# Expert rows fetched by index, in place of dense products over all experts

**Profile.** The page is one execution under the profiler, slowest core; times in us unless marked ns, Lnnn a source line. Parts: engine busy times, 40 slices in busy tenths (PEclk is TensorE's granted clock), DMA queues, the critical chain, the costliest instruction groups (busy, mean ns, idle before and its releaser), DMA issues. The chain is left out here.

```text
span 3934.4 us, 65506 instructions
## 1 busy us (share of the span) xinstructions
PE 3768.6 (96%) x25498; PEld 3347.1 (85%) x25498; DVE 2425.1 (62%) x3549; ACT 1685.7 (43%) x2273; POOL 150.4 (4%) x234
## 2 busy tenths in 40 slices
PE   8999799999999999999999999999999889998999
PEld 8974599987788888888888888898998779898889
DVE  5599755459677755556555555554695754565454
ACT  4464444342444444444444444433444433343453
POOL 0002000000000000000000000000000000000000
PEclk9999899999999999999999999999998889999999
DMA  6544355454666677667777776466343015543345
GB/s 225 179 151 141 96 170 161 129 177 147 217 220 219 222 249 240 208 205 269 239 238 238 238 239 208 149 182 202 116 128 113 2 57 171 171 136 130 116 124 166
DMA packets 190117, 687.09 MB, mean 175 GB/s; under 512 B 26680, under 2 KB 29240, under 8 KB 187328
## 3 DMA queue, kind: packets, MB, share of 16 engines
q1 hardware_dynamic: 172912, 609.37, 49.9%
q0 software_dynamic: 16960, 74.46, 5.1%
q10 hardware_dynamic: 16, 0.02, 0.0%
HBM read 641.80 MB, written 41.96 MB: 174 GB/s over the span
## 5 line engine op out<-in xcount | busy, mean ns | idle before, releaser
L2701 DVE TENSOR_TENSOR dense_weights_trailing<-weight_ring,dense_weights_leading 128x1024 fp32r<-128x1024 f32 x512 | 626.8, 1225 | 543.2 <-ACT dense_weights_leading L2595 542.7
L2595 ACT ACTIVATE dense_weights_leading<-weight_ring 128x1024 fp32r<-128x1024 f32 x512 | 542.4, 1060 | 761.7 <-PE dense_banks L2538 350.7
L392 DVE TENSOR_TENSOR held_trailing<-weight_ring,held_leading 128x1024 fp32r<-128x1024 f32 x440 | 536.5, 1225 | 465.4 <-ACT held_leading L387 462.6
L387 ACT ACTIVATE held_leading<-weight_ring 128x1024 fp32r<-128x1024 f32 x440 | 464.3, 1058 | 766.0 <-PE lin_in_acc L558 240.2
L2510 PE MATMUL dense_banks<-pe_parts,dense_weights_leading 128*128 128x512 f32 x2048 | 729.4, 402 | 2.0 <-DVE dense_weights_trailing L2701 2.0
L2538 PE MATMUL dense_banks<-dense_weights_leading,dense_act_parts 128*128 128x512 f32 x2048 | 630.6, 389 | 2.6 <-DVE dense_weights_trailing L2701 2.6
L2510 PE MATMUL dense_banks<-pe_parts,dense_weights_trailing 128*128 128x256 f32 x2048 | 553.2, 280 | 0.0
L2538 PEld LDWEIGHTS dense_banks<-dense_weights_leading,dense_act_parts 128*128 128x128 f32 x2048 | 384.3, 188 | 82.8 <-DVE dense_weights_trailing L2701 3.0
L2510 PEld LDWEIGHTS dense_banks<-pe_parts,dense_weights_leading 128*128 128x128 f32 x2048 | 378.0, 188 | 79.9 <-DVE dense_weights_trailing L2701 2.2
L2538 PE MATMUL dense_banks<-dense_weights_trailing,dense_act_parts 128*128 128x512 f32 x1024 | 398.3, 389 | 0.0
L2510 PEld LDWEIGHTS dense_banks<-pe_parts,dense_weights_trailing 128*128 128x128 f32 x2048 | 387.4, 189 | 10.7
(11 more groups left out here) (737 smaller groups left out, 6796.7 us busy)
## 6 DMA issues: line engine op xcount, KB each, us to landing
weight_ring<-in_w_up SPq DMA_DIRECT2D x256, 512.0 KB, 4.3
weight_ring<-in_w_down SPq DMA_DIRECT2D x256, 512.0 KB, 4.3
weight_ring<-in_w_in SPq DMA_DIRECT2D x176, 512.0 KB, 3.6
weight_ring<-in_w_out SPq DMA_DIRECT2D x112, 512.0 KB, 4.2
weight_ring<-in_w_att SPq DMA_DIRECT2D x64, 512.0 KB, 3.6
weight_ring<-in_w_gate SPq DMA_DIRECT2D x40, 512.0 KB, 3.6
weight_ring<-in_w_key SPq DMA_DIRECT2D x32, 512.0 KB, 3.7
weight_ring<-in_w_value SPq DMA_DIRECT2D x32, 512.0 KB, 3.6
```

What stands on the lines that cost most here:

```text
L387: self.nc.scalar.activation(leading, x, ACT.Copy).then_inc(self.led, 1)
L392: return self.nc.vector.tensor_tensor(trailing, x, leading.bitcast(F32), ALU.subtract)
L2595: nc.scalar.activation(ring.leading[:, b], ring.ring[:, b], ACT.Copy).then_inc(split_led, 1)
L2701: v.tensor_tensor(ring.trailing[:, b], ring.ring[:, b], ring.leading[:, b].bitcast(F32), ALU.subtract).then_inc(signal, 1)
```

**Old kernel.**

- median of 2 runs: 3932.2 us (3930.06 to 3934.35)
- profiled execution: 3934.35 us, span 3934.4 us
- TensorE, VectorE, ScalarE, GpSimd busy: 96%, 62%, 43%, 4% of the span
- moved: 687.09 MB, mean 175 GB/s
- mean granted TensorE clock: 0.975

**Reference program.**

```python
s1, i1 = lax.top_k(s[..., 0, :], PEER_TOPK)
s2, i2 = lax.top_k(s[..., 1, :], PEER_TOPK)
...
top_s, pos = lax.top_k(cand_s, PEER_TOPK)
idx = jnp.take_along_axis(cand_i, pos, axis=-1)
g = jax.nn.softmax(top_s, axis=-1)
...
u = jnp.take(u_tab, it, axis=0)
act = jax.nn.gelu(jnp.einsum("td,tkd->tk", xt, u))
v = jnp.take(v_tab, it, axis=0)
return jnp.einsum("tk,tkd->td", gt * act, v)
```

**Change tried.**

`dense_experts` goes, and `gathered_experts` comes. The tables are passed as they are, and the jobs `up` and `down` leave the ring.

- Tokens come to lie on partitions: h, scaled by the norm's gain, is turned on TensorE into `hn` (two token tiles of 128 x 2048).
- The stage works in 16 groups: two token tiles of eight heads. A group has 16 picks per token. For one pick of all 128 tokens of a tile, one indirect transfer from GpSimd fetches 128 rows of 2048 numbers, each partition the row that its own index names, into one of eight slots.
- A u row is multiplied by the norm's scale and by `hn`, and summed to one number per token, in one VectorE instruction. ScalarE applies the curve per group; VectorE multiplies by the weights.
- For a v row, ScalarE puts the 128 coefficients on the diagonal of a 128 x 128 tile (`spread`), and TensorE multiplies it with the row tile in four matmuls of 512 columns, in plain f32, collecting a token tile's 128 picks in four banks.
- The stream is u0, u1, then v0, u2, v1, u3 and so on to v14, v15. A transfer waits until the row eight places before it has been used: by VectorE if it is a u row (`dotted`), by TensorE if it is a v row (`added`).
- The choice is cut into eight units, each of two heads of one token tile. Unit 0 comes first; VectorE makes the others ahead of u groups 1, 2, 4, 6, 8, 10 and 12. Every second u group waits for the next unit's indices.
- The memory products have one accumulator of two banks, and TensorE's turns stand one ahead of each of the v groups 5 to 12. The memory features no longer take x's room, so x is neither stored nor fetched back.

```diff
-    ("peer_q", 2, 8), ("memk2", 1, 8), ("memv2", 1, 8), ("memk3", 1, 8), ("memv3", 1, 8), ("up", 32, 8), ("down", 32, 8),
+    ("peer_q", 2, 8), ("memk2", 1, 8), ("memv2", 1, 8), ("memk3", 1, 8), ("memv3", 1, 8), 
...
+    UNITS = 8
+    HEADS = 2
...
+        counted(v.tensor_reduce(first[:], hit_a, AX.X, ALU.add))
+        dve.wait_ge(step, at_col)
+        then(v.tensor_reduce(second[:], hit_b, AX.X, ALU.add))
+        then(v.scalar_tensor_tensor(out=first[:], in0=first[:], scalar=float(PEER_KEYS), in1=second[:], op0=ALU.mult, op1=ALU.add))
+        mine = slice((u % 4) * H * TOPK, (u % 4 + 1) * H * TOPK)
+        v.tensor_copy(self.index[:, u // 4, mine], first[:]).then_inc(self.picked, 1)
...
+def gathered_experts(k, ring, scale, query, keys, mem, here):
...
+    groups, per, slots, spreads = TILES * PEER_HEADS, TOPK, ROW_SLOTS, 8
+    stream = [(0, "u"), (1, "u")] + [x for g in range(groups) for x in ((g, "v"), (g + 2, "u")) if x[0] < groups]
...
+            @block.gpsimd
+            def _(pool):
+                for n, (g, kind, j) in enumerate(items):
+                    if j == 0:
+                        if kind == "u" and g % 2 == 0:
+                            pool.wait_ge(choice.picked, g // 2 + 1)
+                        stored = {(8, "v"): 0, (11, "u"): 1, (14, "u"): 2, (14, "v"): 3}.get((g, kind))
+                        if stored is not None:
+                            memory.store(pool, stored)
+                    if n >= slots:
+                        g0, kind0, j0 = items[n - slots]
+
+                        pool.wait_ge(dotted if kind0 == "u" else added, g0 * per + j0 + 1)
+                    t, first = place(g)
+                    nc.gpsimd.indirect_dma_start(rows[:, n % slots], None, a["peer_u" if kind == "u" else "peer_v"],
+                                                 bass.IndirectOffsetOnAxis(ap=index[:, t, first + j:first + j + 1], axis=0)
+                                                 ).then_inc(landed[n % slots], 16)
...
+                for g in range(groups):
+                    ahead_of(g)
+                    for j in range(per):
+                        n, i = at[g, "v", j], g * per + j
+                        pe.wait_ge(spread_made, i + 1)
+                        lands(pe, n)
+                        for q in range(4):
+                            mm = nc.tensor.matmul(total[:, q], spread[:, i % spreads], rows[:, n % slots, q * WIDE:(q + 1) * WIDE],
+                                                  start=g % PEER_HEADS + j == 0, stop=g % PEER_HEADS == PEER_HEADS - 1 and j == per - 1)
+                        mm.then_inc(added, 1)
...
+                    for j in range(per):
+                        i = g * per + j
+                        if i >= spreads:
+                            act.wait_ge(added, i - spreads + 1)
+                        nc.scalar.activation(spread[:, i % spreads], k.const("ident"), ACT.Copy,
+                                             scale=coef[:, t, first + j:first + j + 1]).then_inc(spread_made, 1)
...
+                    for j in range(per):
+                        n = at[g, "u", j]
+                        lands(dve, n)
+                        v.scalar_tensor_tensor(out=rows[:, n % slots], in0=rows[:, n % slots], scalar=inv[:, t:t + 1], in1=hn[:, t],
+                                               op0=ALU.mult, op1=ALU.mult,
+                                               accum_out=dots[:, t, first + j:first + j + 1]).then_inc(dotted, 1)
+                        if j == 2 and g > 0:
+                            weigh(g - 1)
```

More of the change, by code:

```diff
@@ L2623, in up_tile @@
-                def up_tile(i, m, before, wide=False):
-                    for c in range(8):
-                        at, b = up_piece(i, m, c)
-                        lead(at, b, ring.landings(i, per, up_base + 8 * m + c))
-                        if at_tile(i, m, 0) and c == 2:
-                            memory.evict_on_scalar(act, 3)
-                        if before and c % 2 == 1:
-                            lay_out(i, m - 1, *divmod(c // 2, 2))
-                        if not at_tile(i, m, 0):
-                            if c == 2:
-                                lower(i, m - 1, wide and not at_tile(i, m, lay_to))
-                            if c == 4:
-                                curve(i, m - 1)
@@ L2686, in _ @@
-                with act.Fori(1, groups - 1) as g:
-                    for c in range(8):
-                        down_step(g, c)
-                for c in range(8):
-                    down_step(groups - 1, c, c + ahead < 8)
-                for n in range(4):
-                    act.wait_ge(ring.freed, down_piece(groups - 1, 28 + n)[0] + 1)
-                    nc.scalar.activation(out[:, :, n * WIDE:(n + 1) * WIDE], banks[:, 2 * n:2 * n + 2], ACT.Copy).then_inc(copied, 1)
+                place_x(0)
@@ new lines, in _ @@
+                place_x(1)
+                choice.raise_on_scalar(act, 0)
+                for g in range(groups):
+                    ahead_of(g)
+                    t, first = place(g)
+                    act.wait_ge(dotted, (g + 1) * per)
+                    nc.scalar.activation(curve[:, t, first:first + per], dots[:, t, first:first + per],
+                                         ACT.Gelu_apprx_tanh).then_inc(curved, 1)
+                    act.wait_ge(weighed, g + 1)
+                    for j in range(per):
[4 more added lines that the diff above has]
+                                             scale=coef[:, t, first + j:first + j + 1]).then_inc(spread_made, 1)
@@ L2695, in _ @@
+                take(1)
             @block.vector
@@ new lines, in _ @@
+                dve.wait_ge(inv_made, 1)
+                for g in range(groups):
+                    ahead_of(g)
+                    t, first = place(g)
+                    if g % PEER_HEADS == 0:
+                        dve.wait_ge(x_placed, 4 * (t + 1))
+                    for j in range(per):
[6 more added lines that the diff above has]
+                            weigh(g - 1)
@@ L2828, in narrow @@
+        gathered_experts(k, ring, scale, query, keys, h, here)
 def narrow(k, name, x, norm, out, width, twice):
```

774 lines of the change are left out of this document (244 added, 530 removed).

**Predicted.** TensorE was taken to bound the 1616 us expert stage. Lead-in 23, u0 and u1 85, 14 periods 1218, last v groups 113, tail 10 and memory transfers 10 made 1459, so 3775 us in all; range 3690 to 4250.

**After the run.** New time over old: 0.9725, so faster.

The changed kernel takes 3824.2 us (median of 2 runs, 3820.0 to 3828.4) against 3932.2 us: a ratio of 0.9725, 95% interval 0.9696 to 0.9753. It is faster by 108 us; forecast were 157 us, to 3775. The time lies inside the range of 3690 to 4250 us, 49 us above the forecast.

The account below looks back on a forecast made before the run.

Parts of the forecast that it names:

- The lead-in, u0 and u1: Start of the expert stage: 23 us before the first row, then 85 us for the first two u groups.
- The transfer, 2.58 us: Each indirect transfer of 128 rows of 8 KB takes 2.58 us, bounds 2.40 and 3.0 us.
- that rival: Scattered rows move at 350 GB/s, 3.0 us per transfer: 3906 us in all; chance 0.15, shared with GpSimd at 2.7 to 3.1 us.
- TensorE, 16 x 3.44 + 2.5 = 57.5 us: One v group on TensorE: sixteen v rows of 3.44 us plus 2.5 us lost to the clock's restart.
- The rival of half clock: TensorE stays at half clock in v groups, 6.88 us per v row: 4610 us in all; chance 0.03.
- The return and nine transfers, 6.3 + 23.2 = 29.5 us: Rest of a period after TensorE's v group: 6.3 us from freed slot to landed row, then nine transfers of 2.58 us.
- GpSimd, 1.3 us: Each indirect transfer's instruction holds GpSimd 1.3 us, bounds 0.54 and 4.0 us.
- The mild rival: GpSimd's u issues wait out VectorE's dot products, 3.7 us each: 4068 us in all; GpSimd's pace as a whole, chance 0.24.
- VectorE, 2.36, and ScalarE, 0.39 us: VectorE takes 2.36 us per u row, ScalarE 0.39 us per scaled copy for a v row, the latter hidden.
- The choice: Choosing experts in eight units of 17 us on VectorE; v groups hide all but units 0 and 1.
- The memory's transfers, 10 us: Memory products' weights, input and stores need 52 us of transfer; slack in eight groups hides most, 10 us charged.
- Tail, 10 us: End of the expert stage: eviction, turning back and the last adds, 10 us.

Follow-up runs that it names:

- the run with all units first: The changed kernel with all eight units of choice ahead of the first u row, GpSimd waiting for the eighth: 3927.1 us, ratio 0.9985.
- the faster one of fours: The changed kernel with v and u rows alternating in runs of four after u0 and u1, some memory and choice steps moved: 3723.8 us, ratio 0.9472.

**Why the prediction was right in direction and 49 us short.**

- **The bound.** Right. 2317 us outside the stage stayed, and the stage changed its owner.
- **The lead-in, u0 and u1.** The first v row began at 984.1 us, and 876 + 23 + 85 gives 984. That is luck, two errors that cancel. The first indirect transfer was issued at 888.0 us, 12 us into the stage and not 23, and from there to the first v row it was 96.1 us and not 85. Without unit 1's wait it is 86.6 us (the run with all units first), so unit 1 costs 9.5 us where some 3 were charged.
- **The transfer, 2.58 us.** Right within its bounds: where the share is 1.01 the rate is 420 GB/s, 2.50 us per row. The gather is no slower than the plain streams of the earlier trace rows, so that rival falls.
- **TensorE, 16 x 3.44 + 2.5 = 57.5 us.** In the timeline 58.2 and 56.6 us, on average over the six periods without a memory turn 57.5. The last v group, which follows another without a wait, takes 55.1, so the clock's loss is 2.4 us, as charged. The rival of half clock falls: the granted clock in a v group is 0.98 (1614.5 to 1672.5 us).
- **The return and nine transfers, 6.3 + 23.2 = 29.5 us.** In the period shown it is 29.4 us, from 1130.12 to 1159.56, but that is the shortest of the six; on average it is 30.7, so that a period is 57.5 + 30.7 = 88.3 us where 87.0 were forecast. At 2.50 us nine transfers are 22.5 us, which leaves 8.2 us for the slot's return, 1.9 more than charged, against 0.7 saved on the transfers. About 1.0 us of the 1.9 goes with the second operand of the dot products (29.7 us without it); the rest is open.
- **GpSimd, 1.3 us.** Measured 1.24 us with the 0.30 us to the next, undisturbed. The mild rival's mechanism, waiting for a dot product, exists. Its price was wrong: it took 1.3 + 2.36 = 3.7 us for every u transfer, as if each waited for a whole dot product. The dot products themselves are not held up (2343 to 2419 ns), so each issue falls into one already under way and waits out the rest of it, one issue to a dot product: 2.27 us apart where VectorE never pauses, below the 2.50 us of a transfer and the 2.7 us from which GpSimd would decide.
- **VectorE, 2.36, and ScalarE, 0.39 us.** Measured 2.35 (and 0.08 us to read the sum out) and 0.40, both hidden.
- **The choice.** 15.8 us for a unit where 17 were taken; hidden but for units 0 and 1, as forecast and as the run with all units first shows.
- **The memory's transfers, 10 us: the step that failed.** "the period below leaves 4 us of slack in each of eight groups, 35 us, so 10 to 20 us stay" supposed that the transfers fall into the slack. The slack lies in the later part of a v group, while TensorE works through its rows (from 1092 to 1132 us the share is 0.88). The ring asks when a memory turn has read its pieces, and that turn stands behind the v group, where the share is 1.01. So the eight periods are on average 93.12 - 88.27 = 4.85 us longer, 39 us in all, where 10 were charged. Asked for later they cost nothing: the eight average 88.4 us and the six 88.5.
- **Tail, 10 us.** 16 us.

The account of the miss: 39 - 10 = 29 us for the memory's transfers, 14 x 1.3 = 18 us for the periods, 6 for the tail, and 2 less for the last v groups (111): the 51 us between 1459 and 1510.

The forecast's own formula held the larger find unused. It says that a period costs 87 us where the transfers need 82.6, and that this comes from runs of sixteen over eight slots. Shorter runs took that away: 3723.8 us. The memory's transfers are not free there, since nothing is slack any more: 87.1 us against 79.4.

**What to carry to other kernels.**

Slack in a transfer-bound loop has a place as well as a size: before charging other transfers against it, look at when their requests are released, and whether that is the half of the period that has room. When two engines free the slots of one ring at different paces, try runs of half the window; over the eight slots here four rows were best, ahead of eight, one and sixteen, and worth 100 us where the whole change was worth 108. And work that must precede a long stage pays only for the piece that the first transfer needs: eight units in place of one block decided between 3824 and 3927 us.

**What the runs showed of the hardware.**

- An indirect transfer of 128 rows of 8 KB holds GpSimd 0.94 us and 0.30 us more to the next. When it starts during a VectorE instruction of 128 x 2048 with two SBUF operands (2352 ns), it ends 0.81 us behind that instruction, after 1.97 us or 2.19 us where such instructions follow each other; during one with a single operand (2285 ns) it takes 0.94 us. The plain issues of the earlier trace rows had shown nothing of this.
- Rows of 8 KB scattered over 134 MB move at 415 to 420 GB/s to the one core of this kernel, with the share at 1.01, for 1100 us on end. The Trainium skill, "SBUF — State Buffer", section "Summary: rules for kernel authors", advises an estimate of 358 GB/s for HBM to SBUF; the measurement differs and decides.
- In that state landings take long, since transfers queue: the time to landing of the row transfers, for the changed kernel and then for the faster one of fours:

```profile
DMA to landing us min/median/max: 5.4/10.3/19.1
```
```profile
DMA to landing us min/median/max: 5.2/12.7/20.4
```

  The median of the faster kernel is the longer one: 12.7 us, an estimated five transfers of 2.50 us in the queue. A long landing time is no sign of a slow transfer.
